# Two memory sums for the expert blocks instead of one, joined by GpSimd in the last stage

**Trace summary.** How to read it: one execution, slowest core, us unless ns; L and a number is a source line. 1 busy time by engine, 2 the same in 40 slices (tenths; PEclk the granted TensorE clock), 3 DMA queues, 4 the chain that set the end, 5 groups by cost and what they waited for, 6 DMA issues and landing times. The chain is left out here.

```text
span 2842.7 us, 39660 instructions
## 1 busy us (share of the span) xinstructions
PE 2492.1 (88%) x13074; PEld 2134.2 (75%) x13075; DVE 1293.4 (46%) x1669; ACT 1009.5 (36%) x1135; POOL 422.5 (15%) x326
## 2 busy tenths in 40 slices
PE   8829989989989986999999879998899989899970
PEld 3319879879879875999998668777777767788760
DVE  1222233234233233112245865665667776556634
ACT  1223012013013012222133415565666665555632
POOL 0010000000000000000000552233333223232320
PEclk9969989999999997999999989999999999999985
DMA  7433134133023014224233445988899998888946
GB/s 270 150 62 67 16 62 70 21 61 77 15 63 76 15 48 120 45 44 100 45 109 139 140 166 190 295 282 255 267 299 311 333 329 258 279 248 238 289 113 207
DMA packets 194263, 438.77 MB, mean 154 GB/s; under 512 B 17450, under 2 KB 122155, under 8 KB 177466
## 3 DMA queue, kind: packets, MB, share of 16 engines
q1 hardware_dynamic: 157338, 326.43, 36.8%
q0 software_dynamic: 34368, 102.10, 14.9%
q10 hardware_dynamic: 2464, 8.91, 0.8%
HBM read 367.43 MB, written 85.16 MB: 159 GB/s over the span
## 5 line engine op out<-in xcount | busy, mean ns | idle before, releaser
L2076 DVE TENSOR_TENSOR wgul<-raw,wguh 128x1536 fp32r<-128x1536 f32 (+1 forms) x192 | 295.9, 1577 | 34.6 <-ACT wguh L1732 31.6
L1373 POOL DMA_INDIRECT acc_d<-ys,idx x97 | 184.3, 1900 | 634.7 <-DMA acc_d<-ys,idx 420.4
L1732 ACT ACTIVATE wguh<-raw 128x1536 fp32r<-128x1536 f32 (+1 forms) x192 | 244.1, 1339 | 22.6 <-DMA raw<-we_up 19.0
L1527 PE MATMUL side<-wguh,xe1l 128*128 (+1 forms) x424 | 182.3, 430 | 13.1 <-issue 13.1
L689 PE MATMUL acc<-h_hi,wi0hi 128*128 128x384 f32 (+1 forms) x480 | 175.4, 365 | 0.0
L1527 PE MATMUL side<-wguh,xe0l 128*128 (+1 forms) x416 | 173.9, 418 | 0.6 <-DVE wgul L2076 0.6
L1528 PE MATMUL side<-wgul,xe1h 128*128 (+1 forms) x424 | 171.4, 404 | 0.0
L1529 PE MATMUL side<-wguh,xe1h 128*128 (+1 forms) x424 | 171.1, 404 | 0.0
L689 PE MATMUL acc<-h_lo,wi0hi 128*128 128x384 f32 (+1 forms) x480 | 166.2, 346 | 0.0
L689 PE MATMUL acc<-h_hi,wi0lo 128*128 128x384 f32 (+1 forms) x480 | 166.0, 346 | 0.0
L1529 PE MATMUL side<-wguh,xe0h 128*128 (+1 forms) x416 | 165.4, 398 | 0.0
(11 more groups left out here) (396 smaller groups left out, 5694.4 us busy)
## 6 DMA issues: line engine op xcount, KB each, us to landing
raw<-we_gate SPq DMA_DIRECT2D x64, 1024.0 KB, 9.1
raw<-we_up SPq DMA_DIRECT2D x64, 1024.0 KB, 12.4
rawd<-we_down SPq DMA_DIRECT2D x64, 1024.0 KB, 7.1
win<-w_in SPq DMA_DIRECT2D x50, 512.0 KB, 9.1
slab<-w_ada SPq DMA_DIRECT2D x16, 1536.0 KB, 7.1
wr<-w_in SPq DMA_DIRECT2D x16, 512.0 KB, 8.2
yc_d<-hT POOLq DMA_DIRECT2D x4, 1088.0 KB, 5.5
og_d<-ogT POOLq DMA_DIRECT2D x4, 1088.0 KB
```

What stands on the lines that cost most here:

```text
L1373: pool.indirect_dma_start(out=g.acc_d, out_offset=bass.IndirectOffsetOnAxis(ap=g.idx[:, b:b + 1], axis=0), in_=ys[u], in_offset=None, comp ...
L1527: M(out, x[1], w[0], start=first, stop=False)
L1732: A(wgu[0][:, 1 - p, :, lo:hi, :], src[:, :, lo:hi, :], ACT.Copy).then_inc(gu_hi, 1)
L2076: V.tensor_tensor(wgu[1][:, 1 - p, :, lo:hi, :], src[:, :, lo:hi, :], wgu[0][:, 1 - p, :, lo:hi, :].bitcast(F32), ALU.subtract).then_inc(g ...
```

**Starting point.**

| what | value |
|---|---|
| time, median of 3 runs | 2850.41 us (2830.58 to 2853.73) |
| profiled execution, its time and its span | 2844.84 us, 2842.7 us |
| busy over the span: TensorE, VectorE, ScalarE, GpSimd | 2492.1, 1293.4, 1009.5, 422.5 us |
| accumulates into `acc_d`: starts, first to last | 1762.1 to 2776.6 us, 97 of them |
| from issue to landing, an accumulate (median) | 9.1 us |
| from issue to landing, a gather into `xg` (median) | 8.9 us |
| last stage | 2789.8 to 2842.7 us |

**Reference program.**

```python
def _moe(h, ...):                       # T = 1024 + 64 tokens, D = 1024, 64 experts, top 8
    ...                                 # routing; tokens sorted by expert, padded to blocks of 128 rows
    def run(args):
        tok, e = args
        xb = hpad[tok]                                          # gather 128 rows
        act = jax.nn.silu(xb @ we_gate[e]) * (xb @ we_up[e])    # 1024 -> 256
        return act @ we_down[e]                                 # 256 -> 1024
    out = lax.map(run, (tok_buf.reshape(n_blocks, MOE_BLOCK), blk_e)).reshape(P, D)
    routed = jnp.zeros((T + 1, D), out.dtype).at[tok_buf].add(out * w_buf[:, None])[:T]
    shared = (jax.nn.silu(h @ ws_gate) * (h @ ws_up)) @ ws_down
    return routed + shared
...
x = x + g2[:, None] * ffn
return _rmsnorm(x, final_norm_w), ...
```

**Patch.** There are two sums in memory. Even blocks add into `acc_d[0]`, which also gets the shared expert's rows, and odd blocks into `acc_d[1]`, which is filled with zeros early in the kernel (1216 rows; before, only 128 rows of the one sum were). An accumulate waits for the last accumulate into its own sum only. ScalarE, before it overwrites `ys[u]`, waits for the landing itself instead of a count that GpSimd raised. In the last stage a third load for each tile brings `acc_d[1]`, and GpSimd adds the two before VectorE's multiplication.

```diff
-        acc_d = nc.dram_tensor("acc_d", [TPAD, D], F32, kind="Internal").ap()
+        acc_d = [nc.dram_tensor(f"acc_d{i}", [TPAD, D], F32, kind="Internal").ap() for i in range(2)]
...
-        blank = [g.h2_d[T:TPAD], g.acc_d[T:TPAD]]
+        blank = [g.h2_d[T:TPAD], g.acc_d[0][T:TPAD], g.acc_d[1]]
...
             def scatter(u, c):
                 pool.wait_ge(ys_ready[u], c + 2)
-                if 2 * c + u > NSH:
-                    pool.wait_ge(y_out[1 - u], 16 * (c - 4))
-                    pool.sem_inc(y_free[1 - u], 1)
+                if c > 5 - u:
+                    pool.wait_ge(y_out[u], 16 * (c - 5 + u))
                 b = 2 * c + u
-                pool.indirect_dma_start(out=g.acc_d, out_offset=bass.IndirectOffsetOnAxis(ap=g.idx[:, b:b + 1], axis=0),
+                pool.indirect_dma_start(out=g.acc_d[u], out_offset=bass.IndirectOffsetOnAxis(ap=g.idx[:, b:b + 1], axis=0),
                                         in_=ys[u], in_offset=None, compute_op=ALU.add).then_inc(y_out[u], 16)
...
             def expert_out(u, c, b):
                 act.wait_ge(y_mm[u], c + 2)
                 if b is not None:
-                    act.wait_ge(y_free[u], c + 1)
+                    act.wait_ge(y_out[u], b)
...
-                    expert_out(u, i, None if first and u == 0 else 0)
+                    expert_out(u, i, None if first and u == 0 else i * 16 - (64 if u else 80))
...
-            expert_out(0, L, 0)
+            landed = [act.value_load(g.row[0:1, 2 * P + 2 - u:2 * P + 3 - u], min_val=LEAST - 6 + u, max_val=NPAIR - 6 + u) for u in range(2)]
+            expert_out(0, L, landed[0] * 16)
             split_h(1, L)
-            expert_out(1, L, 0)
+            expert_out(1, L, landed[1] * 16)
...
# the last stage
-        ya = [sb(f"ya{i}", [P, D]) for i in range(R)]
+        ya = [[sb(f"ya{i}_{j}", [P, D]) for j in range(2)] for i in range(R)]
...
-                sp.dma_start(ya[t % R][0:n, :], g.acc_d[s:s + n, :]).then_inc(t_in[t % R], 16)
+                for j in range(2):
+                    sp.dma_start(ya[t % R][j][0:n, :], g.acc_d[j][s:s + n, :]).then_inc(t_in[t % R], 16)
                 sp.dma_start(xa[t % R][0:n, :], g.x1_d[s:s + n, :]).then_inc(t_in[t % R], 16)
...
+        @blk.gpsimd
+        def _(pool):
+            for t in range(NTT):
+                n = tok(t)[1]
+                pool.wait_ge(t_in[t % R], 48 * (t // R + 1))
+                pool.tensor_tensor(ya[t % R][0][0:n, :], ya[t % R][0][0:n, :], ya[t % R][1][0:n, :], ALU.add).then_inc(both, 1)
...
-                dve.wait_ge(t_in[t % R], 32 * (t // R + 1))
+                dve.wait_ge(both, t + 1)
```

More of the change, by code:

```diff
@@ L178, in build @@
         g = Shared()
-        g.row = sb("row", [1, 2 * P + 2], I32)
+        g.row = sb("row", [1, 2 * P + 3], I32)
         g.idx = sb("idx", [P, NBLK], U32)
@@ L1152, in late_stages @@
         h_mm, hhi, hlo = two("h_mm"), two("hhi"), two("hlo")
-        y_mm, ys_ready, ys_out, y_out, y_free = two("ye_mm"), two("ys_ready"), two("ys_out"), two("y_out"), two("y_free")
+        y_mm, ys_ready, ys_out, y_out = two("ye_mm"), two("ys_ready"), two("ys_out"), two("y_out")
         tail_in = sem("tail_in")
@@ L1325, in _ @@
         def _(pool):
-            pool.sem_inc(y_free[0], 6)
-            pool.sem_inc(y_free[1], 5)
             pool.wait_ge(lready, 1)
@@ L1759, in shared_out @@
                 act.wait_ge(ys_ready[u], c + 2)
-                act.dma_start(g.acc_d[s:s + n, :], ys[u][0:n, :]).then_inc(ys_out[u], 16)
+                act.dma_start(g.acc_d[0][s:s + n, :], ys[u][0:n, :]).then_inc(ys_out[u], 16)
             def expert_out(u, c, b):
@@ L2046, in words @@
                 V.tensor_copy(g.row[0:1, 2 * P:2 * P + 1], cnt_i.bitcast(I32)[0:1, 0:1])
-                V.tensor_scalar(g.row[0:1, 2 * P + 1:2 * P + 2], cnt_i.bitcast(I32)[0:1, 0:1], -5.0, None, ALU.add).then_inc(row_done, 1)
+                V.tensor_scalar(g.row[0:1, 2 * P + 1:2 * P + 2], cnt_i.bitcast(I32)[0:1, 0:1], -5.0, None, ALU.add)
+                V.tensor_scalar(g.row[0:1, 2 * P + 2:2 * P + 3], cnt_i.bitcast(I32)[0:1, 0:1], -6.0, None, ALU.add).then_inc(row_done, 1)
             def copy_row():
@@ L2186, in stage6 @@
         t_in = [sem(f"t6_in{i}") for i in range(R)]
-        gated, x2_ready = sem("gated6"), sem("x2_ready")
+        both, gated, x2_ready = sem("both6"), sem("gated6"), sem("x2_ready")
         sum_ready, root_ready, inv_ready = sem("sum6"), sem("root6"), sem("inv6")
@@ L2241, in _ @@
                 n = tok(t)[1]
-                y, x = ya[t % R][0:n, :], xa[t % R][0:n, :]
-                dve.wait_ge(t_in[t % R], 32 * (t // R + 1))
+                y, x = ya[t % R][0][0:n, :], xa[t % R][0:n, :]
+                dve.wait_ge(both, t + 1)
                 if t == NT:
```

**Predicted.** The prediction took serial accumulate landings, TensorE and the DMA engines to run at nearly the same pace in the expert stage. It summed 2850 - 50 (expert stage) + 16 (last stage) = 2816 us, range 2780 to 2852 us.

**Effect.** Faster: a run takes 1.5% less time than it did.

The kernel after the change takes 2803.72 us (median of 4 runs, 2801.50 to 2805.29) against 2850.34 us for the kernel before, run beside it (4 runs, 2830.58 to 2853.73): a ratio of 0.9853, with a 95% interval from 0.9814 to 0.9893 (worked out from the runs; the two medians alone give 0.9836). The profiled execution spans 2803.0 us against 2842.7, which is 39.7 us less (the medians are 46.6 us apart).

| stretch | before, us | after, us | difference |
|---|---|---|---|
| up to the first accumulate | 1762.1 | 1777.5 | +15.4 |
| expert stage, first accumulate to the last stage | 1027.8 | 953.9 | -73.9 |
| last stage | 52.9 | 71.6 | +18.7 |

The account below looks back on a forecast made before the run.

Parts of the forecast that it names:

- The serial landings set the pace, and gathers stand behind them in GpSimd's program: Expert stage: accumulates landing one after another give starts 10.6 us apart; gathers behind waiting accumulates cost TensorE 64.4 us of waits.
- About 50 us can come back, with a little clock: Expert stage: at most 83 us of TensorE idle time plus a little clock can return; 50 us counted in all.
- the forecast's cap of 83 us: Expert stage: TensorE's idle time, with 542.5 of 600 and 374.2 of 400 us busy, as the most that can return.
- Where the DMA engines are nearly full, only part can come back: Expert stage: DMA share is 0.91 in the first 600 us, so only part of the idle time returns there.
- The last stage loses 16 us: Last stage, 52.9 us wholly on the path: longer loads and GpSimd's add cost 16 us.
- four hops: Last stage's chain: each hop, a load and VectorE's steps, gains about 2 us of add and 2 us of load.
- the forecast's bounds of 1.24 and twice that: Last stage: GpSimd's add, timed by no row, lies between VectorE's 1.24 us and twice that.
- The zeros cost nearly nothing: Early in the kernel: 5 MB of zeros written beside a busy TensorE should cost nearly nothing.
- Two accumulates in flight might slow each other and the weights until nothing is gained: Rival: DMA engines are the real limit, expert stage unchanged, last stage 16 us longer, 2866 us; no separate chance given.

**Why the prediction was right, and where its terms were off.**

The kernel became 1.5% faster, 2803.72 us against 2850.34. The main cause is that accumulates into memory no longer wait for the landing of the one before: with nothing but those waits put back, and both sums, the zeros and the join kept, the kernel took 2874.53 us and its expert stage 1028.4 us, against 953.9 us with the change and 1027.8 us before it. The forecast was 2816 us, from 50 us gained in the expert stage and 16 us lost in the last one.

- **"The serial landings set the pace, and gathers stand behind them in GpSimd's program": right.** GpSimd's idle time that ended with such a landing went from 420.4 to 0.3 us, and TensorE's waits for gathered rows from 64.4 to 0.5 us. (GpSimd had been idle before all 97 accumulates and not before 90: seven more waits, 59.2 us, ended with ScalarE's `ys`.) The order of the program matters more than the number of waits. With only odd accumulates waiting for the even one just before them, the stage took 986.6 us, and GpSimd stood still for landings for 426.8 us, as long as in the kernel before; so that idle time alone is no measure of the loss. With only even ones waiting for the odd one before, which has two gathers in between, it took 957.0 us.
- **"About 50 us can come back, with a little clock": too small.** It was 73.9 us. The idle part of it was near the forecast: TensorE's idle time in the stage fell by 54.9 us, from 108.4 to 53.5 (the forecast's cap of 83 us left out the last 40 us of the stage). The step that failed is the clock, counted as "a little" and given no number: the same matmuls took 919.4 us of busy time before and 900.4 us after, at a granted clock of 0.95 and 0.98, which is 19.0 us more. With the serial waits alone put back it was 921.9 us at 0.96, so this gain comes from the waits as well.
- **"Where the DMA engines are nearly full, only part can come back": right in one stretch.** From 2020 to 2335 us after the change their share was 0.99, ScalarE waited 51.3 us for weights, and TensorE was busy 291.5 of 315 us. The 15 pairs of blocks in it took 314.5 us, about 21 us each, against 325.1 us for the same pairs before: 10.5 of the 73.9 us come from there. In the stretches on both sides, 588 us in all, TensorE was busy 587.0 us at a clock of 1.00, with 18.6 us for a pair, and sets the pace itself. That the DMA engines are the limit in the middle stretch is read from the trace; no run tested it.
- **"The last stage loses 16 us": nearly right.** It lost 18.7 us (52.9 to 71.6). The forecast counted four hops with 2 us of add and 2 us of longer load each. On the chain GpSimd's add takes 2.34 to 2.40 us for a full tile, within the forecast's bounds of 1.24 and twice that, and five of them cost 12.0 us; 6.7 us are left for the rest, mostly loads. The Trainium skill, in "GPSIMD Engine Reference", section "Elementwise — side-by-side cycle accounting", gives 4497 ns for such an add of 2048 elements; half of that, an estimate of 2.25 us, agrees with the 2.34 us of the trace.
- **"The zeros cost nearly nothing": wrong.** The forecast took TensorE for busy there, but the stage lives on weights that arrive by the same DMA engines. While the 4864 KB were written, which took 30.8 us, the second block of weights came 11.4 us after the first instead of 5.5 us, and TensorE idled 12.6 us behind it instead of 6.6 us. With the same fill started at 331 us it was 5.5 us and 5.7 us again. That kernel took 2797.26 us, but the intervals of its ratio and of the changed kernel's overlap, so the price over the whole kernel is not shown. About 6 us of the 15.4 us by which the expert stage started later in the profile fit this. Another 4.4 us lay ahead of the first weights and did not show in the other runs. What made the rest was not found.
- **"Two accumulates in flight might slow each other and the weights until nothing is gained": not so over the stage.** From 2050 to 2200 us an accumulate's landing grew from 10.4 to 12.7 us, but with its own sum's last accumulate about 18.6 us back, nothing waited for it any more.

The three stretches, -73.9, +18.7 and +15.4 us, add up to the 39.7 us between the two spans, but for rounding. The forecast's sum, 34 us less, is nearer to it than its terms are: 23.9 us too little gain in the expert stage stand against 18.1 us of loss that were not counted (15.4 us ahead of that stage and 2.7 us in the last one). That these nearly cancel is luck.

The wait itself can't simply be dropped. The Trainium skill, in "DMA: Bandwidth & Descriptors", section "Two DMAs through the same engine are not ordered", says that a DMA which reads bytes that an earlier one writes can see stale data; no run here tried that.

**What to carry to other kernels.**

Look at what an engine's program stands still for, and at what stands behind it: the same tie to a DMA's landing cost 32.7 us where the program had nothing else to do first, and at most about 3 us where two other issues, one of which had to wait anyway, came in between. An order that two pieces of work need only within one destination can be halved by a second destination, if the joining and the clearing of it are priced as well: here they took back about 25 to 34 of 74 us. Clearing memory is a transfer that loads have to share the DMA engines with; beside the first weights of a stage it made their second block about 6 us late here. Moved to a stretch with few loads it left those weights alone, though a load that it met there took 15.4 us instead of 8.8 us. Once a wait is gone, look for the next limit stretch by stretch: here it is TensorE in most of the stage and the DMA engines in 315 us of it.

**What the runs showed of the hardware that was not expected.**

- Fewer gaps on TensorE paid twice: beside the 54.9 us of idle time, its busy time for the same matmuls fell by 19.0 us, as the mean granted clock rose from 0.95 to 0.98 of 2.4 GHz. With the waits put back both returned (921.9 us, 0.96).
- The landing of an accumulate of 128 rows depends on what is under way. Its median over the kernel before is 9.1 us: 8.1 us for odd blocks, and 10.5 us for even ones, which are issued behind two gathers. In the run in which odd accumulates wait, even ones took 12.3 to 15.2 us while the DMA engines were nearly full (2040 to 2205 us), and about 8 us from 1910 to 2005 us. That the gathers were the reason was not tested apart from the load of the weights.
- A fill of 4864 KB by GpSimd's queue slows loads that the hardware queues have under way: three weight loads of 512 KB beside it took 25.6, 19.4 and 10.7 us to land, against 18.8, 9.2 and 9.2 us in the kernel before and 19.2, 9.0 and 9.1 us with the fill moved away.
